# Halved q weight pieces, two q tiles split one job later, and the norm spread between the row tiles of zb

### Which function is being tuned?

```python
h    = rms_norm(x, norm_pre)
proj = h @ w_in            # xa, b, c, z_a, q, k, v, z_b, g_a, g_b
u_a  = b * causal_conv3(c * xa) * silu(z_a)
y_a  = u_a @ w_proj_a
u_b  = sliding_window_attention_with_sinks(q, k, v, sinks) * silu(z_b)
y_b  = u_b @ w_proj_b
m    = sigmoid(g_a) * y_a + sigmoid(g_b) * y_b
out  = x + rms_norm(m @ w_out, norm_post)
```

### Which lines change?

The q weight pieces 1 to 3 are split in halves, as piece 0 was, with a semaphore for each half. The spread of the norm no longer stands ahead of jobs 6 and 7 but after their k step 2. The splitting of q tiles 2 and 3 (jobs 4 and 5) is named beside job 8 and no longer beside job 7. The low parts of two zb pieces, no longer of one, are made ahead of `x_mean`. `warm` becomes a function and does what it did.

```diff
+NORM_AFTER = 2
...
-SPLIT_BESIDE = {**DRAINED_BESIDE, NORM_JOB: [], NORM_JOB + 1: [3, 1], 5: [], 7: [7, 5]}
+SPLIT_BESIDE = {**DRAINED_BESIDE, NORM_JOB: [], NORM_JOB + 1: [3, 1], 5: [], 8: [5]}
...
-LO_FIRST = {0: (0, 1), 1: (1, 4)}
+LO_FIRST = {0: (0, 2), 1: (2, 4)}
...
                         if k == KT - 1:
                             mm.then_inc(job_done, 1)
+                    if k == NORM_AFTER:
+                        norm_spread()
...
             def q_step(k):
 
-                if k == 0:
-                    pe.wait_ge(half_lo_ready, 1)
-                elif k == 1 or k % 2 == 0:
+                if k % 2 == 0:
+                    pe.wait_ge(half_lo_ready, k // 2 + 1)
+                else:
                     pe.wait_ge(wlo_ready, k // 2 + 1)
...
                 if j == 0:
                     early_jobs()
-                    norm_spread()
...
-            def split_half_hi(h):
+            def split_half_hi(p, h):
 
-                act.wait_ge(half_loaded[h], 16)
-                A.activation(w_hi[:, 0, halves[h]], w_raw[:, 0, halves[h]], ACT.Copy).then_inc((half_hi_ready, whi_ready)[h], 1)
+                if p == 0:
+                    act.wait_ge(half_loaded[h], 16)
+                elif h == 0:
+                    act.wait_ge(raw_loaded[p], 16)
+                A.activation(w_hi[:, p, halves[h]], w_raw[:, p, halves[h]], ACT.Copy).then_inc((half_hi_ready, whi_ready)[h], 1)
...
                     split_kv_hi(k // 2 + 1)
-                    split_hi(k // 2)
+                    split_half_hi(k // 2, 0)
+                    split_half_hi(k // 2, 1)
...
-            def split_half_lo(h):
+            def split_half_lo(p, h):
 
-                dve.wait_ge((half_hi_ready, whi_ready)[h], 1)
-                V.tensor_tensor(w_lo[:, 0, halves[h]], w_raw[:, 0, halves[h]], f(w_hi[:, 0, halves[h]]),
+                dve.wait_ge((half_hi_ready, whi_ready)[h], p + 1)
+                V.tensor_tensor(w_lo[:, p, halves[h]], w_raw[:, p, halves[h]], f(w_hi[:, p, halves[h]]),
                                 ALU.subtract).then_inc((half_lo_ready, wlo_ready)[h], 1)
...
-                    split_lo(k // 2)
+                    split_half_lo(k // 2, 0)
+                    split_half_lo(k // 2, 1)
```

More of the change, by code:

```diff
@@ L447, in q_step, with warm @@
                         mm.then_inc(job_done, 1)
+            def warm(count):
+                for _ in range(count):
+                    nc.tensor.matmul(bank[:, TURN_BANK, 0:P], ident[:, :], ident[:, :], start=True, stop=True)
             def early_jobs():
@@ L554, in _ @@
             pe.wait_ge(ident_ready, 1)
-            for _ in range(WARM):
-                nc.tensor.matmul(bank[:, TURN_BANK, 0:P], ident[:, :], ident[:, :], start=True, stop=True)
+            warm(WARM)
             for j, (kind, tile, first, n) in enumerate(JOBS):
@@ L752, in _ @@
                     split_kv_hi(k)
-                    split_half_hi(k)
+                    split_half_hi(0, k)
                 elif k % 2 == 1:
                     split_kv_hi(k // 2 + 1)
-                    split_hi(k // 2)
+                    split_half_hi(k // 2, 0)
+                    split_half_hi(k // 2, 1)
                 if k % 2 == 1:
@@ L1024, in _ @@
                     split_kv_lo(k)
-                    split_half_lo(k)
+                    split_half_lo(0, k)
                 elif k % 2 == 1:
```

### What did one profiled run look like?

How to read it: one execution, slowest core, us unless ns; L and a number is a source line. 1 busy time by engine, 2 the same in 40 slices (tenths; PEclk the granted TensorE clock), 3 DMA queues, 4 the chain that set the end, 5 groups by cost and what they waited for, 6 DMA issues and landing times.

```text
span 294.6 us, 5526 instructions; the slowest of 8 cores (293.9 to 294.6 us)
## 1 busy us (share of the span) xinstructions
PE 282.4 (96%) x1906; PEld 262.7 (89%) x1906; DVE 190.6 (65%) x270; ACT 159.6 (54%) x288; POOL 3.1 (1%) x12
## 2 busy tenths in 40 slices
PE   7699998999999999999999999999989999999992
PEld 6699998999999999999999988888878888888891
DVE  1575888767965656897674777567192768269242
ACT  3776675466383335838535587856844416326020
POOL 1000100000000000000000000000000000000000
PEclk9799999999999999999999999999999999999999
DMA  5998555779938541764744176476256559624021
GB/s 124 303 321 290 175 175 150 210 224 230 320 100 259 168 143 45 239 214 110 252 150 139 49 238 196 162 214 220 70 150 206 154 167 276 188 73 142 1 73 72
DMA packets 15435, 51.50 MB, mean 175 GB/s; under 512 B 1840, under 2 KB 2352, under 8 KB 15408
## 3 DMA queue, kind: packets, MB, share of 16 engines
q1 hardware_dynamic: 15264, 51.12, 56.4%
q10 hardware_dynamic: 144, 0.02, 0.0%
HBM read 50.09 MB, written 1.05 MB: 174 GB/s over the span
## 4 chain that ended last, share of the span: by engine, by line
PE 89%; DVE 3%; DMA 2%; ACT 2%; issue 1%; DVEq 0%; SPq 0%; POOLq 0%; ACTq 0%
PE bank L370 85%; PE bank L490 2%; DMA w_raw<-pieces 2%; DVE w_lo L839 2%; PE bank L503 1%; ACT w_hi L649 1%; PE bank L526 1%; PE bank L536 0%; ACT probs L666 0%; PE bank L544 0%; DVE x_rows L1113 0%; DVE w_lo L821 0%; DVEq L325 0%; ACT w_hi L633 0%; ACT ub_hi L680 0%
## 5 line engine op out<-in xcount | busy, mean ns | idle before, releaser
L649 ACT ACTIVATE w_hi<-w_raw 128x1024 fp32r<-128x1024 f32 x87 | 88.2, 1052 | 71.7 <-PE bank L370 64.6
L370 PE MATMUL bank<-h_hi,w_hi 128*128 128x256 f32 (+1 forms) x384 | 109.9, 286 | 3.6 <-DVE w_lo L821 2.7
L839 DVE TENSOR_TENSOR w_lo<-w_raw,w_hi 128x1024 fp32r<-128x1024 f32 x87 | 103.7, 1219 | 13.4 <-ACT w_hi L649 12.9
L370 PE MATMUL bank<-h_hi,w_lo 128*128 128x256 f32 (+1 forms) x384 | 108.9, 284 | 0.0
L370 PE MATMUL bank<-h_lo,w_hi 128*128 128x256 f32 (+1 forms) x384 | 108.8, 283 | 0.0
L370 PEld LDWEIGHTS bank<-h_hi,w_hi 128*128 128x128 f32 x384 | 73.5, 192 | 4.2 <-issue 4.2
L370 PEld LDWEIGHTS bank<-h_lo,w_hi 128*128 128x128 f32 x384 | 73.6, 192 | 0.0
L370 PEld LDWEIGHTS bank<-h_hi,w_lo 128*128 128x128 f32 x384 | 73.6, 192 | 0.0
L370 PE MATMUL bank<-w_hi,ua_hi 128*128 128x512 f32 (+1 forms) x72 | 26.7, 371 | 0.0
L370 PE MATMUL bank<-w_hi,ua_lo 128*128 128x512 f32 (+1 forms) x72 | 26.4, 366 | 0.0
L370 PE MATMUL bank<-w_lo,ua_hi 128*128 128x512 f32 (+1 forms) x72 | 26.3, 366 | 0.0
(11 more groups left out here) (124 smaller groups left out, 318.7 us busy)
## 6 DMA issues: line engine op xcount, KB each, us to landing
w_raw<-pieces SPq DMA_DIRECT2D x87, 512.0 KB, 4.6
x_rows<-x_own SPq DMA_DIRECT2D x2, 512.0 KB, 7.1
out<-x_rows SPq DMA_DIRECT2D x4, 256.0 KB, 2.6
stage<-x_turned SPq DMA_DIRECT2D x3, 320.0 KB, 8.3
gate_b<-kv_pieces SPq DMA_DIRECT2D x3, 256.0 KB, 8.8
w_raw<-pieces SPq DMA_DIRECT2D x2, 256.0 KB, 6.5
gpost<-norm_post SPq DMA_DIRECT2D x1, 512.0 KB, 8.9
stage<-x_turned SPq DMA_DIRECT2D x2, 160.0 KB, 4.5
```

The source lines that it names most:

```text
L370: mm = nc.tensor.matmul(dst, s, v, start=first and n == 0, stop=last and n == 2, skip_group_check=shared)
L649: A.activation(w_hi[:, p % RING, :], w_raw[:, p % RAW, :], ACT.Copy).then_inc(whi_ready, 1)
L839: V.tensor_tensor(w_lo[:, p % RING, :], w_raw[:, p % RAW, :], f(w_hi[:, p % RING, :]), ALU.subtract).then_inc(wlo_ready, 1)
```

### How fast was the old version?

| | |
|---|---|
| median of 3 runs | 295.9 us |
| the profiled execution | 296.12 us, span 294.6 us |
| spans of the 8 cores | 293.9 to 294.6 us |
| TensorE (PE) busy | 282.4 us, 96% |
| VectorE (DVE) busy | 190.6 us, 65% |
| ScalarE (ACT) busy | 159.6 us, 54% |
| share of PE in the chain that ended last | 89% |

### Faster or slower?

Change in run time: +0.8%.

The changed kernel took 299.12 us (median of 7 runs, 297.8 to 299.47) and the kernel before 296.89 us (median of 7 runs, its first three among them). The ratio is 1.008 with a 95% interval of 1.0055 to 1.0106: slower by 0.8%, about 2.4 us. The prediction had the right sign, 0.7 us, and a range that ended at 297.4 us. The ratio is taken over undisturbed runs alone.

What follows compares the result with a forecast made beforehand. TensorE, busy 96% of the span, was taken as the bound; 2.0 us lost less 1.3 us gained lengthens its xa wait by 0.7 us: 295.9 + 0.7 = 296.6 us. Predicted 296.5 us, range 295.1 to 297.4 us.

Steps and rivals of the forecast that it cites:

- Splitting two q tiles one job later: On VectorE ahead of the last xa piece: queries' low parts, moved one job later, find ScalarE's copies made; 1.3 us gained.
- The later spread: Norm spread moves behind 18 zb matmuls, 2.2 us; less 0.2 us of key copies' waiting, the xa chain comes 2.0 us later.
- Net 0.7 us on TensorE's path: At the last xa piece: 2.0 - 1.3 = 0.7 us later, so TensorE's 0.8 us wait becomes about 1.5 us.
- the sum: Whole kernel: 295.9 us before plus 0.7 us of longer xa wait gives 296.6 us.
- The slower side: Moved query work still waits on late ScalarE: 1.3 us not gained, xa wait grows by 2.0 us, time 297.9 us.
- halves and early zb pieces cost nothing on the path: Early q and zb work: halves save nothing on the path, and no TensorE wait falls on the two early zb pieces.
- q pieces in halves save nothing: From 9.94 us TensorE runs 126 matmuls without a wait, so halving the other q pieces saves nothing on the path.

### Why was the prediction right on the wait and wrong on the time?

The main cause of the 0.8% (299.12 against 296.89 us) is the place of the norm spread between the zb tiles: it makes TensorE wait 1.8 us for the last xa weight piece, where it had waited 1.04 us in two parts, and on three of the eight cores of the profiled run the granted clock falls to 0.5 behind that wait, which costs each of them about 1.4 us more. With the spread alone put back the kernel took 0.9981 of the time before; with the wait left in place and TensorE kept busy through it, 1.0017.

- **Splitting two q tiles one job later gains 1.3 us on VectorE's chain: right.** The queries' low parts no longer wait for ScalarE, and the chain came 1.83 us late at the keys and 0.54 us late at the last xa piece: 1.29 us gained.
- **The later spread delays that chain by 2.0 us: right, a little high.** It was 1.83 us at the keys' low parts.
- **Net 0.7 us on TensorE's path: right for the wait.** The xa waits went from 1.04 us (0.79, and 0.25 that the table of waits did not list) to 1.8 us, and the kernel in which matmuls filled the wait was 0.5 us slower than before (0.15 to 0.9), which is the cost of the later weights without the clock.
- **The step that failed: the sum ended there.** It took the wait at its own length and priced the matmuls behind it at 0.12 us as ever. Behind the 1.8 us wait they ran 0.21 us apart for some 3 us on cores 0, 4 and 7: two such cores ran 40 matmuls in 6 us where one with its clock at 1.0 ran 53, 1.55 us lost, and from the end of the wait to the end of the span such cores took 248.8 us or more where the others took 247.3 to 247.7. The clock thus took about 1.4 us on each of them, and 1.9 us, good to some 0.8, by the ratios of whole runs: a term that the sum put at nothing and that was larger than the 0.7 us it did hold. The trace of the kernel before had the sign: behind waits of 1.9 to 2.7 us at the start the clock fell on six of eight cores. Since the time is that of the slowest of eight cores, a fall that hits some of them is paid in full. (Core 0, the slowest in the profile, was 1.13 us behind core 3 before the fall, from a longer stretch of low clock at its start; that part is not the spread's.)
- **That it was the clock and no later stall** is shown by the filled wait: 14 matmuls of no use, with the weights no earlier, kept the clock behind the wait at 1.0 on all cores and took the ratio from 1.0080 to 1.0017.
- **The slower side was foreseen with another mechanism.** It was to be 297.9 us by a q split that still waited on ScalarE; that wait did not come. When the spread alone was moved and the q split left in its old place, the waits did grow to 2.9 us, and the time to 302.16 us, of which the clock again took the larger part, about 3.1 of 4.9 us; seven of eight cores fell.
- **That halves and early zb pieces cost nothing on the path: wrong in itself, hidden in the whole change.** These two alone, with the spread and the q split as before, were 0.39% slower: GpSimd's rstd took 1.74 us in place of 0.87, and TensorE waited 0.8 us for it. That q pieces in halves save nothing was read from one core, on which TensorE ran 126 matmuls without a wait; on two other cores it did wait inside that run, 1.33 and 1.21 us at the longest, but these were not the cores that set the time. In the changed kernel the spread stands 18 matmuls later and TensorE shows no wait for rstd. So the later spread saves that 0.8 us, and pays for it with the late xa piece and the clock. Which of the two early parts doubles GpSimd's time was not tried.

The base moved too: the kernel before was 295.9 us in its first three runs and 296.89 us over all seven, so about 1 us of the distance between forecast and time is no effect of the change.

### What carries over to other kernels?

When a change lengthens a wait of a TensorE that is otherwise always busy, price two things: the wait, and the matmuls behind it at the lower clock; here waits of 0.25 and 0.79 us cost only themselves, and one of 1.8 us cost three cores of eight about another 1.4 us. If the wait can't be removed, a few matmuls of no use inside it may be worth most of the loss, as they were here. And where work is moved behind other work because its own engine does not care, follow what waits for its result: ScalarE and VectorE started from the spread, and the weights of the next stage stood in their queues behind it.

### What was not expected of the hardware?

- Whether the clock falls after one and the same wait differs from core to core: the wait for the last xa piece was 1.8 us on all eight cores, and three showed a granted clock of 0.72 from 48 to 54 us, five 1.0. With the spread alone moved, TensorE waited 2.1 us for the third xa piece and 0.2 to 0.8 us for the last; seven of eight fell, three of them to 0.50 to 0.59 over those 6 us, and the one that did not had waited 2.1 and 0.8 us. After 0.8 us for the last piece, with or without the halved q pieces, none of eight did.
- GpSimd's power of 128 x 3 elements took 0.86 or 0.87 us on all eight cores of the kernel before and of the one with the spread alone moved, and 1.72 to 1.75 us on all eight cores of every kernel with the halved q pieces and the early zb pieces, which were only run together. On the cores read, VectorE's low parts began 0.2 us after it in the first two, and 0.2 us ahead of it in the others. The Trainium skill, "GPSIMD Engine Reference" (2. Architecture), says that GpSimd's read and write ports to SBUF are shared with VectorE. The doubled time would fit that, but no run here tells it from other causes, nor why VectorE began later in the kernel before.
